# Mixer A's convolution: GpSimd forms the fourth tap's product and adds it to the sum of the other three

### What does this kernel compute?

```python
def causal_depthwise_conv(x, w):      # A_CONV = 4 taps, 3072 channels
    ...
proj = h @ w_in                        # 1024 -> 3072 (q, k, v) + 1024 (z) + 16
qkv = jax.nn.silu(causal_depthwise_conv(qkv, w_conv))
...
g = -jnp.exp(A_log) * jax.nn.softplus(a + dt_bias)
o = gated_delta_rule_chunked(q, k, v, g, beta)
```

### What was edited?

The third tap index, the one with shift 0 (`i == 3`, the fourth of the four), leaves DVE. POOL forms its product into `third`, a view of the tile `a_dg`, which is free at this time, by two TENSOR_SCALAR instructions of 128 x 256, waits for the two taps that DVE still adds, and adds the product to the sum in place with one TENSOR_TENSOR of 128 x 512. ACT's Silu, and DVE's overwriting of `a_pre`, now wait for that addition (`sa["last"]`). The loads of `conv`, of A's tables and of `a_par` count on one semaphore, `la_tab`: `conv` is now loaded on POOL's queue, and DVE (ahead of the reciprocal of the norm) and ACT (behind the root of it) wait for all twelve loads at the start of the stage. In mixer R the two small loads count with the tables.

```diff
         def other_loads(pool):
             for name in KEPT:
                 pool.dma_start(kept[name][:, :], dram[name]).then_inc(l_ones, 16)
+            pool.dma_start(conv[:, :], dram["vectors"][:, VEC_N:]).then_inc(la_tab, 16)
...
             pool.wait_ge(s_x, 4 * norm_no["A"] + 4)
-            pool.dma_start(a_par[:, 0, :], dram["a_A_log"].broadcast_to([P, AH])).then_inc(la_par, 16)
-            pool.dma_start(a_par[:, 1, :], dram["a_dt_bias"].broadcast_to([P, AH])).then_inc(la_par, 16)
+            pool.dma_start(a_par[:, 0, :], dram["a_A_log"].broadcast_to([P, AH])).then_inc(la_tab, 16)
+            pool.dma_start(a_par[:, 1, :], dram["a_dt_bias"].broadcast_to([P, AH])).then_inc(la_tab, 16)
...
+            third = a_dg[:, :, :, :].rearrange("p m (b x) c -> p m b (x c)", b=2)
+            for m in range(1, 13):
+                pool.wait_ge(sa["in"], m + 1)
+                for b in range(2):
+                    blk = 3 * 24 + 2 * m - 2 + b
+                    ins = nc.gpsimd.tensor_scalar(third[:, m % 2, b], a_pre[:, m % 2, b, 3:3 + SEQ], conv[:, blk:blk + 1], None,
+                                                  ALU.mult)
+                ins.then_inc(sa["third"], 1)
+                pool.wait_ge(sa["conv"], 2 * m)
+                pool.wait_ge(sa["third"], m)
+                nc.gpsimd.tensor_tensor(a_acc[:, m % 2], a_acc[:, m % 2], third[:, m % 2], ALU.add).then_inc(sa["last"], 1)
...
             root(act, "A")
+            act.wait_ge(la_tab, LA)
 
             def finish(m):
 
-                act.wait_ge(sa["conv"], 3 * m)
+                act.wait_ge(sa["last"], m)
...
             nc.vector.memset(a_pre[:, :, :, 0:3], 0.0)
+            dve.wait_ge(la_tab, LA)
             reciprocal_root(dve, "A")
...
-                for i in range(1, 4):
+                for i in range(1, 3):
                     if i == 1:
                         dve.wait_ge(sa["tap"], m)
                     else:
-                        dve.wait_ge(sa["conv"], 3 * (m - 1) + i - 1)
+                        dve.wait_ge(sa["conv"], 2 * (m - 1) + i - 1)
...
                     if 3 <= m <= 14:
-                        dve.wait_ge(sa["conv"], 3 * (m - 2))
+                        dve.wait_ge(sa["last"], m - 2)
```

More of the change, by code:

```diff
@@ L586, in build @@
         y = place("y", [P, KB, TOK], at=h_at)
-        l_vec, l_ones, l_x, l_conv = sem("l_vec"), sem("l_ones"), sem("l_x"), sem("l_conv")
+        l_vec, l_ones, l_x, la_tab = sem("l_vec"), sem("l_ones"), sem("l_x"), sem("la_tab")
+        LA = 16 * (len(TABLES_OF["A"]) + 3)
         s_y = sem("s_y")
@@ L594, in first_loads @@
                 act.dma_start(x[:, 2 * c:2 * c + 2, :], dram["x"][:, 2 * c:2 * c + 2, :]).then_inc(l_x, 16)
-            act.dma_start(conv[:, :], dram["vectors"][:, VEC_N:]).then_inc(l_conv, 16)
         def other_loads(pool):
@@ L622, in first_act @@
             ahead.to(2)
-            act.wait_ge(l_conv, 16)
         def scaled_x(dve, st, dst, c):
@@ L737, in build @@
             L_LEVELS = [2, 4, 8, 16, 32, 64]
-        la_tab, la_par = sem("la_tab"), sem("la_par")
         sa = {n: sem("sa_" + n) if "A" in stages else None for n in (
[1 row of a table removed]
[1 row of a table added]
             "eG", "dl", "kd", "kc", "sqk", "ss", "sn", "rn", "vt", "ve", "kt", "ke", "dg", "bc", "bcu", "dec", "kq", "kqu",
@@ L819, in a_pe @@
                 if m == 9:
-                    pe.wait_ge(la_tab, 16 * len(TABLES_OF["A"]))
+                    pe.wait_ge(la_tab, LA)
                     pe.wait_ge(sa["g"], 1)
@@ L954, in a_act @@
                     nc.scalar.activation(a_beta[:, :, :], a_nat[:, :, 0:AH], ACT.Sigmoid).then_inc(sa["beta"], 1)
-                    act.wait_ge(la_par, 32)
                     nc.scalar.activation(a_eA[:, :], a_par[:, 0, :], ACT.Exp).then_inc(sa["eA"], 1)
@@ L1060, in a_dve @@
                     dve.wait_ge(sa["nat"], 1)
-                    dve.wait_ge(la_par, 32)
                     nc.vector.tensor_tensor(a_ad[:, :, :], a_nat[:, :, AH:16], a_par[:, 1:2, :].broadcast_to([P, 2, AH]),
@@ L1105, in a_dve @@
                                         col4(a_kc[:, t, h0:h0 + 4]), ALU.mult).then_inc(sa["ke"], 1)
-            dve.wait_ge(la_tab, 16 * len(TABLES_OF["A"]))
+            dve.wait_ge(la_tab, LA)
             def bank(n):
@@ L1524, in build @@
         IN_R = len(mixer_r_in_slots())
+        LR = 16 * (len(TABLES_OF["R"]) + 2)
         def in_tok(m):
@@ L1538, in r_pool @@
                 pool.dma_start(dst, dram[n]).then_inc(sr["tab"], 16)
-            pool.dma_start(r_par[:, 0, :], dram["ret_decay_fwd_2"].broadcast_to([P, RH])).then_inc(sr["par"], 16)
-            pool.dma_start(r_par[:, 1, :], dram["ret_decay_bwd_2"].broadcast_to([P, RH])).then_inc(sr["par"], 16)
-            pool.wait_ge(sr["tab"], 16 * len(TABLES_OF["R"]))
+            pool.dma_start(r_par[:, 0, :], dram["ret_decay_fwd_2"].broadcast_to([P, RH])).then_inc(sr["tab"], 16)
+            pool.dma_start(r_par[:, 1, :], dram["ret_decay_bwd_2"].broadcast_to([P, RH])).then_inc(sr["tab"], 16)
+            pool.wait_ge(sr["tab"], LR)
             pool.wait_ge(sr["lg"], 1)
@@ L1583, in r_pe @@
                 if m == 1:
-                    pe.wait_ge(sr["tab"], 16 * len(TABLES_OF["R"]))
+                    pe.wait_ge(sr["tab"], LR)
                     pe.wait_ge(s_std, norm_no["R"] + 1)
@@ L1748, in head_copy @@
                 nc.scalar.activation(r_y[:, y_of(h), QT], ps[:, 3, QT], ACT.Copy).then_inc(sr["yc"], 1)
-            act.wait_ge(sr["par"], 32)
+            act.wait_ge(sr["tab"], LR)
             nc.scalar.activation(r_lg[:, :, :], r_par[:, :, :], ACT.Exp).then_inc(sr["wx"], 1)
@@ L1850, in r_dve @@
             dve.wait_ge(s_rstd, norm_no["R"] + 1)
-            dve.wait_ge(sr["tab"], 16 * len(TABLES_OF["R"]))
+            dve.wait_ge(sr["tab"], LR)
             dve.wait_ge(sr["wx"], 1)
```

### What did one profiled run look like?

The page is one execution under the profiler, slowest core; times in us unless marked ns, Lnnn a source line. Parts: engine busy times, 40 slices in busy tenths (PEclk is TensorE's granted clock), DMA queues, the critical chain, the costliest instruction groups (busy, mean ns, idle before and its releaser), DMA issues.

```text
span 1766.1 us, 29782 instructions
## 1 busy us (share of the span) xinstructions
PE 1615.1 (91%) x12612; PEld 1540.6 (87%) x12612; DVE 1061.5 (60%) x1214; ACT 705.9 (40%) x780; POOL 97.6 (6%) x91
## 2 busy tenths in 40 slices
PE   5999998789799999999977899997999588799997
PEld 5999998669699999999966899997988366699997
DVE  5665587467266655665557566647555664566653
ACT  5333475300253335333445433334356332353332
POOL 1000200210000001000100000012012000000001
PEclk9999998899899999999989999998999778899999
DMA  7555665200055556554641355473552021355552
GB/s 252 178 166 175 192 191 168 72 1 1 1 162 179 164 174 216 174 179 157 214 148 49 119 185 177 138 238 109 157 166 75 24 72 48 107 185 178 170 172 69
DMA packets 243952, 247.37 MB, mean 140 GB/s; under 512 B 5056, under 2 KB 242384, under 8 KB 243872
## 3 DMA queue, kind: packets, MB, share of 16 engines
q1 hardware_dynamic: 242064, 242.89, 42.9%
q0 software_dynamic: 944, 2.12, 0.4%
q10 hardware_dynamic: 864, 1.22, 0.2%
HBM read 245.16 MB, written 1.05 MB: 139 GB/s over the span
## 4 chain that ended last, share of the span: by engine, by line
PE 78%; DVE 10%; ACT 7%; issue 3%; DMA 1%; POOL 1%; ACTq 0%; DVEq 0%; POOLq 0%
PE ps L317 21%; PE ps L319 21%; PE ps L318 21%; ACT whi L282 4%; DVE wlo L288 3%; PE ps L893 1%; PE ps L908 1%; PE ps L907 1%; PE ps L859 1%; PE ps L1729 1%; PE ps L926 1%; PE ps L1564 1%; ACT uhi L352 1%; PE ps L1630 1%; PE ps L1700 1%
## 5 line engine op out<-in xcount | busy, mean ns | idle before, releaser
L317 PE MATMUL ps<-uhi,whi 128*128 128x256 f32 (+1 forms) x2440 | 696.4, 285 | 36.9 <-DVE ulo L364 36.9
L318 PE MATMUL ps<-ulo,whi 128*128 128x256 f32 (+1 forms) x2440 | 694.1, 284 | 0.0
L319 PE MATMUL ps<-uhi,wlo 128*128 128x256 f32 (+1 forms) x2440 | 693.1, 284 | 0.0
L288 DVE TENSOR_TENSOR wlo<-raw,whi 128x2048 fp32r<-128x2048 f32 (+3 forms) x261 | 536.1, 2082 | 178.2 <-ACT whi L282 178.2
L317 PEld LDWEIGHTS ps<-uhi,whi 128*128 128x128 f32 x2440 | 468.0, 192 | 42.3 <-issue 26.4
L282 ACT ACTIVATE whi<-raw 128x2048 fp32r<-128x2048 f32 (+3 forms) x261 | 446.1, 1723 | 137.5 <-PE ps L319 137.0
L319 PEld LDWEIGHTS ps<-uhi,wlo 128*128 128x128 f32 x2440 | 468.6, 192 | 0.0
L318 PEld LDWEIGHTS ps<-ulo,whi 128*128 128x128 f32 x2440 | 465.6, 191 | 0.4
L317 PE MATMUL ps<-hhi,whi 128*128 128x256 f32 x944 | 266.3, 282 | 3.6 <-DVE hlo L1186 3.6
L319 PE MATMUL ps<-hhi,wlo 128*128 128x256 f32 x944 | 266.5, 282 | 0.0
L318 PE MATMUL ps<-hlo,whi 128*128 128x256 f32 x944 | 264.9, 281 | 0.0
(11 more groups left out here) (321 smaller groups left out, 1696.0 us busy)
## 6 DMA issues: line engine op xcount, KB each, us to landing
raw<-in_ffn_w_gu SPq DMA_DIRECT2D x88, 1024.0 KB, 5.6
raw<-in_ffn_w_down SPq DMA_DIRECT2D x32, 768.0 KB, 4.7
raw<-in_w_in SPq DMA_DIRECT2D x22, 1024.0 KB, 5.3
raw<-in_ffn_w_down SPq DMA_DIRECT2D x32, 640.0 KB, 4.5
raw<-in_a_w_in SPq DMA_DIRECT2D x16, 1024.0 KB, 5.9
raw<-in_w_ffn_gate SPq DMA_DIRECT2D x11, 1024.0 KB, 5.4
raw<-in_w_ffn_up SPq DMA_DIRECT2D x11, 1024.0 KB, 6.3
raw<-in_b_w_in SPq DMA_DIRECT2D x6, 1024.0 KB, 7.0
```

Of the source, the lines that this page charges most:

```text
L288: nc.vector.tensor_tensor(wlo[:, s, 0:n], raw[:, s, 0:n], whi[:, s, 0:n].bitcast(F32), ALU.subtract).then_inc(w_lo, 1)
L317: nc.tensor.matmul(o, whi[:, s, w], hi, start=(first and k == 0), stop=False)
L318: nc.tensor.matmul(o, whi[:, s, w], lo, start=False, stop=False)
L319: ins = nc.tensor.matmul(o, wlo[:, s, w], hi, start=False, stop=(last and k == nk - 1))
```

### How long did it take before?

| what | value |
|---|---|
| median of 3 runs | 1760.85 us (1757.41 to 1764.44) |
| profiled execution: own time / span on the core | 1767.92 us / 1766.1 us |
| busy share: PE, DVE, ACT, POOL | 91%, 60%, 40%, 6% |
| share of the chain that ended last: PE, DVE, ACT | 78%, 10%, 7% |
| projections of mixer A (m = 1 to 16) | about 215 to 328 us from the span's start |

### Faster or slower?

New time over old: 1.0032, so close to no change.

The changed kernel has a median of 1767.72 us (1761.13 to 1770.16, 8 runs) beside 1760.97 us (1757.41 to 1764.44, 8 runs) of the kernel before, taken on the same chip. The ratio is 1.0032, with an interval of 1.0017 to 1.0047: 5.6 us slower, 3.0 to 8.3. The interval leaves out 1, though the difference is under the 0.5% that the prediction took for the least that can be told from no change. The median lies inside the predicted range, 4.4 us above the 1763.3 us that were forecast.

What follows compares the result with a forecast made beforehand. PE's wait for `a_g`, paced by the loop `a_pre`, tap 0, `whi`, `wlo`, was the bound; 0.95 + 0.9 + 0.55 = 2.4 us later makes 1770.3 us profiled, 1763.3 us unprofiled; range 1757 to 1770.

Steps and rivals of the forecast that it cites:

- the taps do not pace the stage: DVE's 0.92 us less of taps per iteration gains 0; the rival, taps pace, gave 1754.1 us, chance 0.05.
- The rival of products that lock: POOL's products and VectorE exclude each other in the projections: period 6.8 instead of 5.67 us, 1768.7 us in all; chance 0.14.
- The way through `a_g`: Behind slot 9 PE idles 5.36 us for `a_g`; it and everything after come 2.4 us later.
- slot 9's `wlo`: In the projections PE may wait about a microsecond for it, swallowed by the longer wait at `a_g`.
- The start, 0.95 us: Stage start: reciprocal and `whi` of slot 3 wait for `a_par`, so DVE and ACT start 0.95 us later.
- The addition, 0.18 us an iteration: POOL's addition holds up `wlo` by 0.18 us in iterations 2, 3, 4, 7 and 8: 0.9 us (0 to 1.8).
- ACT's Silu, 0.55 us: In iteration 5 ACT's Silu waits for POOL's addition; the delay of 0.55 us (0.3 to 0.8) passes on to `a_g`.
- The products, cost 0: POOL's two products per iteration take 1.5 to 1.74 us and end 2.6 us before they are needed: 0.
- a sign of being wrong: Taps of over 0.5 us or products that wait for `wlo` would show that products lock.
- The loss at half clock: Slot 10 behind `a_g` takes 7.95 instead of 5.65 us: 2.3 us lost in both kernels, left out, bounds plus or minus 2.3.

Runs made afterwards that it cites:

- loads alone: Kernel before with only the change's loads and early waits, DVE keeping its six taps: 1765.21 us (1.0016), again 1766.04 us (1.0014).
- products alone: Changed kernel, but VectorE adds GpSimd's product and GpSimd makes only products: 1764.39 us, ratio 1.0018 to the kernel before.
- wait undone: Changed kernel with the early wait for the loads moved behind work on slots 3 and 4: 1764.00 us (1.0007), again 1767.48 us (1.0027).
- the copy: Kernel before, unchanged, measured as if it were another: 1762.60 us, ratio 1.0006.
- loads with the late wait: Kernel before with only the change's loads, the early wait moved behind work that doesn't need it: 1764.82 us, ratio 1.0006.
- late sums: PE's sums of `a_g` at slot 11 instead of 9: kernel before 1754.90 us, changed kernel 1759.37, GpSimd products with DVE adding 1754.02 us.

### Why was the prediction right, and where it was off?

**That the taps do not pace the stage: right.** With 0.92 us of taps less per iteration, DVE waits longer for `whi` (1.08 us where it was 0.16), and no `a_pre` comes sooner.

**The forecast of 1763.3 us: in range, but 4.4 us low.** The rival of products that lock gave 1768.7 us, nearer to the 1767.72 measured. What speaks for the forecast's way are the landmarks, not the median; that the median fell inside the range owes something to its width.

**The way through `a_g`: right.** Take the wait away and the kernel before gains 7 to 8 us; the change costs as much as `a_g` is late, in the stage, 2.8 us in the trace with the one-column matmuls at its end. PE also waits 1.46 us for slot 9's `wlo`, as the prediction had it, and the wait for `a_g` is then only 1.0 us longer (6.38 beside 5.36).

**The start, 0.95 us: right within its range.** 0.57 to 0.99 in the profiles with the early wait, as `a_par` lands 4.8 to 5.2 us after its issue.

**The addition, 0.18 us an iteration: right where it stands alone.** The differences of the gaps between `a_pre`, iterations 2 to 8, are 0.19, 0.38, 0.46, 0.32, 0.29, 0.18 and 0.44 us. In 2 and 7 the products before were not held up, and the value is the predicted one.

**ACT's Silu, 0.55 us: right.** In iteration 5 the Silu waits for GpSimd's addition and begins 3.96 us behind its `a_pre`, 0.61 later than before; from there ScalarE works without a stop, as predicted, and the `whi` that the next `wlo` needs begins 0.62 us later:

```profile
249.82 0.63 ACT L959 ACTIVATE a_qkv<-a_acc 128x512 f32<-128x512 f32 x1 [0.53 <-POOL a_acc L798]
...
256.71 1.90 ACT L282 ACTIVATE whi<-raw 128x2048 fp32r<-128x2048 f32 x1
```

**The products, cost 0, "hidden by POOL's own idleness": the term that was mis-sized.** The seven differences sum to 2.26 us, where 0.9 and 0.55 were predicted for the addition and for ACT's Silu, 1.45 together. Of the 0.8 us missing 0.74 lie in iterations 3, 4 and 8. GpSimd is idle there, but it can't use the time: the products begin right behind the addition, and then `wlo` is running. The first stands still until `wlo` is done. So the products reach into the taps of the next block, one tap takes 0.70 instead of 0.48 us, the next addition starts 0.2 us later and holds up `wlo` by 0.4 us (2.68) instead of 0.2 (2.48). The cover that the prediction named has a hole just where it was to be used.

**The rival of products that lock: half true, and a sign of being wrong that came.** The prediction named taps of over 0.5 us, or products that wait for `wlo`, as what would show it wrong. Both came: the products that begin inside a `wlo` wait, and a tap takes 0.70 us. The one row that the prediction followed had GpSimd first, and it holds: the same meeting is in all fourteen profiles, a TENSOR_SCALAR of 128 x 768 with a `wlo` that begins inside it, and the `wlo` takes 2.29 us each time. No product of the convolution was ever in that place. The other order, a product that begins inside a `wlo`, had no row. The rival's period of 6.8 us did not come, since it needed taps and products to take turns in full; they overlap, at a cost of 0.2 us, and the `a_pre` are 5.9 to 6.1 us apart in iterations 2 and 3. On this the Trainium skill, "SBUF — State Buffer", section "SBUF: two separate sides", says that whichever of the two begins first has the shared port for the whole instruction. For a product that comes second the trace agrees (2.96 us instead of 0.92); for a one-input instruction that comes first it does not (`wlo` 2.29 us at 1287.55).

**The loss at half clock, the same in both: right in the profiles, and too low in the timed runs.** Slot 10 takes the same time behind `a_g`: its `a_pre` at 283.02 is 7.98 us behind PE's first matmul of the slot at 275.04, and it was 7.96 before. But the seven timings of the experiments in which `a_g` came later and PE waits for it (loads alone twice, the change twice, products alone, wait undone twice) have a mean clock 0.0013 to 0.0024 below that of the kernel before in their session; the two in which `a_g` is where it was (the copy, loads with the late wait) are within 0.0004. At 0.98 us for each 0.001 that is 1.3 to 2.4 us. At equal clock the change costs 3.2 and 3.4 us, near the 2.8 of the trace; the rest of the 4.1 and 6.0 us of those two ratios is put down to the clock. That the later `a_g` lowers it is what the nine timings suggest. The place is narrowed by the landmarks: from the first one-column matmul to the next norm's reciprocal the eight profiles with a later `a_g` and PE waiting for it take 214.9 to 218.2 us (mean 216.5), the three with `a_g` in its old place 212.2 to 215.4 (mean 214.1), and what follows is the same in both, as told above. So the clock's part, about 2 us, most likely lies in the rest of mixer A; eleven profiles with a spread of 3 us suggest it and no experiment shows it, nor why the clock falls for longer there. The two kernels without the change's additions and with late sums take 216.5 us there too, so a later `a_g` can't be the whole of it.

Left open: where and why the clock is lower, and why the first timing of the change with the early wait undone lies 1.8 us below its trace at equal clock.

### What carries over to other kernels?

Where an engine already waits for another in every turn of its loop, an instruction less beside that wait buys idle time and nothing else; look first for the wait that stands in the loop (here VectorE's wait for `whi`). Work given to GpSimd has to be placed, not only counted: a two-input addition that meets a long two-input VectorE instruction holds it up, and products behind it are then locked out for the rest of that instruction, so idle time of GpSimd beside such an instruction is no cover. And where one small result ends a long wait of PE, its consumer is the thing to move: doing the sums two slots later gained 7 to 8 us, where this change lost time.

### What did the runs show of the hardware?

- A one-input GpSimd product of 128 x 256 with a scalar of its own per partition takes 0.92 us alone; a third of the 2.21 us of 128 x 768 would be 0.74, so it has a fixed part of about 0.27 us.
- Exclusion between the two engines went by order. A one-input GpSimd instruction (TENSOR_SCALAR, 128 x 768, 2.21 us) first and a `wlo` inside it: 2.29 us, nothing, in each of fourteen profiles. `wlo` first, then a product: 2.95 to 2.98 us instead of 0.92, in 10 of the change's 24. A two-input addition of 128 x 512 that is running when `wlo` begins: `wlo` stands until it is done, and takes 2.47 to 2.94 us.
- A product beside the taps cost one side or the other: one tap 0.70 instead of 0.48 us (0.56 to 0.63 where the product began ahead of the taps), or the first product 1.33 to 1.41 us instead of 0.92 with the taps as ever.
- The timed runs of one kernel spread over 9 to 16 us in a session (1757.20 to 1767.17, 1757.86 to 1766.72 and 1759.01 to 1775.15 for the kernel before), and 0.98 us for each 0.001 of mean granted clock (0.946 to 0.961 over all) accounts for all but 1.6 us of scatter.
